# Attention loop of a two-layer trunk: TensorE issues weighted sums, transposes and then the scores two heads ahead

### What is the reference?

```python
# S = 256, G = 2 groups of R = 8 heads, Dh = 64, query blocks of 128
s_s = jnp.einsum('bqgrd,bqgnkd->bqgrnk', qb, ks) + bias_s
...
p_s = masked_softmax(s_s, mask_s)
o_s = jnp.einsum('bqgrk,bqgkd->bqgrd', p_s.astype(dt), vs.reshape(B, Q_BLOCK, G, n_sel_tok, Dh))
...
s_w = jnp.einsum('bqgrd,bkgd->bqgrk', qb, kw) + bias_w
p_w = masked_softmax(s_w, mask_w[:, None, None, :])
o_w = jnp.einsum('bqgrk,bkgd->bqgrd', p_w.astype(dt), vw)
...
o = (gates[:, :, 0, :, :, None] * o_cmp + gates[:, :, 1, :, :, None] * o_s
     + gates[:, :, 2, :, :, None] * o_w)
return o.reshape(B, S, N_HEADS * Dh) @ w_o
```

### What was edited?

In each step of the loop TensorE issues the same three groups of instructions in another order: before, the scores of step n + 2, the transposes of step n - 1, the weighted sums of step n - 3; after, the weighted sums, the transposes, the scores. The waits inside the three functions stay as they are, and so do the programs of the other engines and what follows the loop.

```diff
             for n in range(NA):
+                if n >= 3:
+                    weighted(n - 3)
+                if n:
+                    transposes(n - 1)
                 if n + 2 < NA:
                     scores(n + 2)
                 if n == 0:
                     compressed_scores(1)
-                if n:
-                    transposes(n - 1)
-                if n >= 3:
-                    weighted(n - 3)
                 if n in (3, 7):
                     compressed_probs(n // 4)
                 if n in (5, 9):
```

### What did one profiled run look like?

The page is one execution under the profiler, slowest core; times in us unless marked ns, Lnnn a source line. Parts: engine busy times, 40 slices in busy tenths (PEclk is TensorE's granted clock), DMA queues, the critical chain, the costliest instruction groups (busy, mean ns, idle before and its releaser), DMA issues.

```text
span 1584.0 us, 21582 instructions
## 1 busy us (share of the span) xinstructions
PE 1537.5 (97%) x8051; PEld 1301.1 (82%) x8051; DVE 1242.8 (78%) x1127; ACT 1029.9 (65%) x971; POOL 27.9 (2%) x39
## 2 busy tenths in 40 slices
PE   7899999999989799999999999999999999999997
PEld 7889999889978688888888888888888888888886
DVE  6864544567676688898898898898898899889886
ACT  5744444365465477777777777776776777777774
POOL 1000000010000100000000000000000000000000
PEclk9999999989889899999999999999999999999999
DMA  9559855455401489999999999999999999999970
GB/s 303 201 128 219 297 186 186 160 179 202 134 28 41 153 310 372 355 353 372 359 346 373 367 340 368 367 346 363 367 352 351 376 346 350 379 348 350 379 286 27
DMA packets 209374, 448.23 MB, mean 283 GB/s; under 512 B 9307, under 2 KB 53691, under 8 KB 209324
## 3 DMA queue, kind: packets, MB, share of 16 engines
q1 hardware_dynamic: 204780, 431.41, 76.7%
q0 software_dynamic: 4112, 15.34, 4.2%
q10 hardware_dynamic: 432, 0.79, 0.2%
HBM read 442.26 MB, written 5.24 MB: 283 GB/s over the span
## 4 chain that ended last, share of the span: by engine, by line
PE 89%; DVE 6%; ACT 2%; issue 1%; DMA 1%; SPq 1%; DVEq 0%; ACTq 0%
PE ps L1579 23%; PE ps L1581 23%; PE ps L1580 23%; PE ps L1608 4%; PE ps L1610 4%; PE ps L1609 4%; PE ps L2069 2%; DVE wlo L988 1%; DMA raw<-in_rg_w_in_dram 1%; PE ps L1953 1%; PE ps L1892 1%; PE ps L1597 1%; ACT whi L594 1%; PE ps L2042 1%; PE ps L2041 1%
## 5 line engine op out<-in xcount | busy, mean ns | idle before, releaser
L988 DVE TENSOR_TENSOR wlo<-raw,whi 128x2048 fp32r<-128x2048 f32 x409 | 931.9, 2281 | 241.4 <-ACT whi L594 239.1
L594 ACT ACTIVATE whi<-raw 128x2048 fp32r<-128x2048 f32 x409 | 780.0, 1909 | 359.9 <-PE ps L1581 258.0
L1579 PE MATMUL ps<-whi,xeh 128*128 128x512 f32 x896 | 359.1, 401 | 2.4 <-DVE xel L1451 2.4
L1581 PE MATMUL ps<-whi,xel 128*128 128x512 f32 x896 | 354.3, 395 | 0.0
L1580 PE MATMUL ps<-wlo,xeh 128*128 128x512 f32 x896 | 353.9, 395 | 0.0
L1581 PEld LDWEIGHTS ps<-whi,xel 128*128 128x128 f32 x896 | 168.5, 188 | 40.8
L1579 PEld LDWEIGHTS ps<-whi,xeh 128*128 128x128 f32 x896 | 168.4, 188 | 40.4 <-issue 2.6
L1580 PEld LDWEIGHTS ps<-wlo,xeh 128*128 128x128 f32 x896 | 168.6, 188 | 38.0
L1579 PE MATMUL ps<-whi,hth 128*128 128x512 f32 x448 | 178.5, 398 | 0.0
L1608 PE MATMUL ps<-xTh,whi 128*128 128x256 f32 x608 | 174.5, 287 | 3.3 <-ACT xrp L683 1.6
L1581 PE MATMUL ps<-whi,htl 128*128 128x512 f32 x448 | 177.2, 395 | 0.0
(11 more groups left out here) (303 smaller groups left out, 1494.2 us busy)
## 6 DMA issues: line engine op xcount, KB each, us to landing
raw<-in_moe_w_gu_dram SPq DMA_DIRECT2D x224, 1024.0 KB, 5.1
raw<-in_moe_w_down_dram SPq DMA_DIRECT2D x112, 1024.0 KB, 5.1
raw<-in_ffn_w_gu_dram SPq DMA_DIRECT2D x24, 1024.0 KB, 6.4
raw<-in_ffn_w_down_dram SPq DMA_DIRECT2D x12, 1024.0 KB, 5.0
raw<-in_rg_w_in_dram SPq DMA_DIRECT2D x8, 1024.0 KB, 13.1
raw<-in_ple_w_gate_dram SPq DMA_DIRECT2D x8, 1024.0 KB, 5.0
raw<-in_rg_w_out_dram SPq DMA_DIRECT2D x4, 1024.0 KB, 13.2
raw<-in_nsa_w_q_dram SPq DMA_DIRECT2D x4, 1024.0 KB, 5.4
```

Source lines behind the costliest of these rows:

```text
L594: nc.scalar.activation(whi[:, n % SPL, 0:width], raw[:, n % RAW, 0:width], ACT.Copy)\
L988: v.tensor_tensor(wlo[:, n % SPL, 0:width], raw[:, n % RAW, 0:width], whi[:, n % SPL, 0:width].bitcast(F32), ALU.subtract).then_inc(lo_don ...
L1579: mm(to, sh, mh_, start=start, stop=False)
L1581: return mm(to, sl, mh_, start=False, stop=stop)
```

### How long did it take before?

| | before |
|---|---|
| median of 3 runs | 1585.06 us |
| the profiled execution's own time | 1585.86 us |
| its span | 1584.0 us |
| TensorE busy in the span | 1537.5 us (97%) |
| VectorE busy | 1242.8 us (78%) |
| ScalarE busy | 1029.9 us (65%) |
| TensorE's share of the chain that ended last | 89% |
| mean granted TensorE clock | 0.982 |

### What happened to the run time?

The kernel with the change took 1576.26 us (median of 4 runs, 1575.58 to 1577.43) against 1585.74 us for the kernel before, run in the same comparison (1581.69 to 1586.55).

What follows compares the result with a forecast made beforehand. The prediction took TensorE to set the pace where the change acts; of at most 5.0 us of waiting it expected about two thirds back: 1585.06 - 3.4 = 1581.7 us, range 1577 to 1586.

Steps and rivals of the forecast that it cites:

- What bounds the loop: Loop, 454 to 494 us: TensorE sets the pace, busy 34.43 of 40.00 us; its 5.57 us idle is nearly all one wait.
- How the old order makes the wait: Loop: VectorE's copy waits for weighted sums issued last, leaving one iteration to copy, gather and evict; the new order gives almost two.
- The ceiling, "at most 5.0 us": Loop, 454 to 494 us: no instruction goes away, so only the scores' wait for VectorE, 5.0 us in 8 waits, can be gained.
- Two thirds of it back, 3.4 us: Loop: about two thirds of the scores' 5.0 us wait was expected back, 3.4 us.
- The expected new wait of the transposes for the exponentials: Blocks of 128 keys: VectorE and ScalarE near their limit, so part of the wait moves to the transposes; no separate size given.
- The way to the other side: Loop: late ScalarE delays scores behind transposes, 0.15 us over each of 32 heads, costing 5 us, for 1590 us; slower: chance 0.11.
- The gain reaches the end: Behind the loop: the products follow on TensorE, so the 3.4 us gain reaches the kernel's end, for 1581.7 us.

### Why the prediction had the right direction and too small a size

The main cause of the 9.5 us is the one that the prediction named. In each step of the loop TensorE makes scores (L1927), transposes the probabilities of an earlier step and makes weighted sums; VectorE copies the transposed probabilities out of PSUM and evicts the scores (L1357), which frees their bank. TensorE was ready for the next scores before their bank was free, because in VectorE's own program the eviction stands behind a copy that waited for the weighted sums TensorE had only just issued. With the scores moved to the end of the step the eviction has time for this, and the wait goes. By the rows of TensorE's weight loads (PEld) it was 8.4 us in the kernel before and 0.7 us after, 7.7 us less. With the scores moved alone the kernel took 1576.88 us, ratio 0.9943, and the wait was 0.2 us; with the sums and transposes swapped alone it took 1584.11 us, ratio 0.9989, the wait still 9.9 us. At a like clock the new order is worth 8.2 us, and about 1.5 us belong to a shorter stretch at the low granted clock. Rows of the two kernels from 422 to 500 us (in all, times, longest), before and then after:

```profile
PEld ps L1927 <- DVE nmx L1357: 8.4, 13, 1.0
```
```profile
PEld ps L1927 <- DVE nmx L1357: 0.7, 2, 0.4
```

Point by point:

- **What bounds the loop.** The prediction said TensorE, with its idle time nearly all one wait. That held: from 454 us on its matmul row is busy 34.43 of 40.00 us before, and 30.75 of 31.00 us after.
- **How the old order makes the wait.** It said that VectorE may copy only behind the last sums, and so has one step to copy, add up the branches (the gather) and evict. It held, if not shown for all of the wait: with a third buffer for the transposed probabilities, which frees the copy from the sums and moves nothing, the wait fell from 8.4 to 4.4 us in the profiled run, and the kernel took 1578.07 us. The rest of that wait was not taken apart.
- **The ceiling, "at most 5.0 us".** This step failed. It counted the wait of the matmul rows, and only from 454 to 494 us. The weight loads' row has 6.5 us in that stretch, and 8.4 us over the whole loop. The matmul rows hide a part because their ends are modelled: a group of sums with 1.00 us in its row lets the next scores follow 487.95 - 487.14 = 0.81 us after its start where nothing waits. The sums at 461.00 us could so have been followed by scores at 461.81; they came at 462.47, a gap of 0.66 us. The matmul row says 0.47 and the weight load's row 0.60.

```profile
487.14 1.00 PE L1953 MATMUL ps<-vn,PTs 128*128 128x64 f32 x8
487.95 0.48 PE L1927 MATMUL ps<-kdh,q 128*128 128x512 f32 x1
...
462.47 0.19 PEld L1927 LDWEIGHTS ps<-kdh,q 128*128 128x128 f32 x1 [0.60 <-DVE nmx L1357]
```

- **Two thirds of it back, 3.4 us.** This term was mis-sized too, and nothing had been given for the two thirds: the order's own part measured about 8 us. The expected new wait of the transposes for the exponentials in the short steps of 128 keys came to 0.2 us, though VectorE was 94% busy from 454 to 485 us; the sums waited 1.9 us for a copy instead. From step 6 of the loop's 32 on (its first product starts at 445.96 us before and at 444.99 us after), where both traces are at the full clock, the way to the output projection takes 497.52 - 445.96 = 51.56 us before and 488.76 - 444.99 = 43.77 us after, 7.8 us less. The scores' wait by the weight loads, from 446 us on, is 7.3 us before and 0.7 us after, 6.6 us less:

```profile
PEld ps L1927 <- DVE nmx L1357: 7.3, 11, 1.0
```
```profile
PEld ps L1927 <- DVE nmx L1357: 0.7, 2, 0.4
```

The other 1.2 us stand in no row of that wait. Steps in which nothing waits are also a little shorter in the new order: from sums to sums 488.94 - 487.14 = 1.80 us before, and from sums at 457.27 us to sums at 459.03 us 1.76 us after, for the same products. Over some 25 steps that is about 1 us, an estimate; no run tested it. A row before, then two after:

```profile
488.94 1.00 PE L1953 MATMUL ps<-vn,PTs 128*128 128x64 f32 x8
```
```profile
457.27 1.00 PE L1953 MATMUL ps<-vn,PTs 128*128 128x64 f32 x8
...
459.03 1.00 PE L1953 MATMUL ps<-vn,PTs 128*128 128x64 f32 x8
```

- **The clock was left out.** Up to step 6 the granted clock (the third figure from the end) is at its lower level for a while, less long in the kernel after; before and then after:

```profile
422.00:446.00 24.00, 22.91 (x111) 21.69 (x111) 10.57 (x51) 7.23 (x31) 0.00 (x0) 0.57 0.13 44
```
```profile
422.00:445.00 23.00, 20.57 (x116) 19.73 (x116) 11.61 (x53) 7.99 (x33) 0.00 (x0) 0.70 0.14 47
```

With the levels 0.50 and 1.00 that is 2 x 0.43 x 24 = 20.6 us at 1.2 GHz before and 2 x 0.30 x 23 = 13.8 us after. In this pair of profiles the way from the first scores to step 6 took 25.2 us before and 23.0 us after, 2.2 us less. Over the runs the part is smaller: four runs of the kernel before at a mean clock of 0.985 took 1584.6 us in the mean and eight at 0.982 took 1586.9 us, so 0.002 more, the usual distance between the two kernels, is worth about 1.5 us. At a like mean clock, 0.984, the kernel before took 1585.4 us (three runs) and those with the scores last, with or without the swap, 1577.2 us (four runs): 8.2 us are the order's own. The shorter low stretch does not come from the wait that went away: with the sums and transposes swapped alone, where the wait stayed, the mean clock from 422 to 446 us was 0.72 as well, as in the kernel after, and with the third buffer it was 0.57 as before. With one profile of each, whether an order shortens it at all stays open.
- **The way to the other side.** The forecast's loss was late exponentials, 0.15 us for each head. With the scores moved alone the transposes did come to wait for them, 4.1 us by the weight loads, but only 0.3 us by the matmuls, and the time was the same.
- **The gain reaches the end.** It said that the products behind the loop follow on TensorE. That held: 8.8 us at the output projection, 8.4 us at the end of the span.

The Trainium skill bears on both readings. Its page Perfetto Trace Analysis, section Identifying the Most-Contended Engine, says that the busy share of the matmuls is not a good measure of how close TensorE is to its limit, because pipelined matmuls look smaller in the trace, and names the busy share of the weight loads as one to use instead. The trace agrees: in the loop TensorE made 263 products in 40 us before and 248 in 31 us after, 1.22 times as many per us; the busy share of the matmul row rose by a factor of 1.15 (34.43 of 40.00 us to 30.75 of 31.00), that of the weight loads by 1.19 (31.13 of 40.00 us to 28.73 of 31.00). The same page, section Optimization Strategy, says that a gap repeating on the engine that should be saturated can mean too few buffers; the third buffer, which took such a gap from 8.4 to 4.4 us, agrees.

### What carries over to other kernels?

A wait can be set by what stands ahead of the awaited instruction in the other engine's program. Where TensorE stops again and again for an eviction, look at what the evicting engine is itself waiting for: here it was TensorE's own last group, and issuing the scores later in the step broke the ring; a third buffer for what is copied loosened it. Read TensorE's waits over the whole loop, and from the rows of the weight loads beside those of the matmuls. Where both rows of an instruction wait, the matmul row can say too little (6.2 us against 8.4 us here). Where only the weight loads wait, it can cost nothing: with the scores moved alone the weight loads of the transposes waited 4.1 us, their matmuls 0.3 us, and the time was that of the whole change. If the new order leaves slack on both sides, count all of the wait as gain.

### What did the runs show of the hardware?

The granted clock fell while TensorE's row was fully busy. In the kernel before it went from 1.00 to 0.50, from 2.4 to 1.2 GHz, during 64 products of 15 columns with little else, which began after 1.2 us of idle time; here in stretches of 2 us (the clock is the third figure from the end):

```profile
422.00:424.00 2.00, 1.40 (x13) 1.41 (x13) 1.44 (x10) 0.88 (x5) 0.00 (x0) 1.00 0.95 287
424.00:426.00 2.00, 2.00 (x18) 2.00 (x18) 0.00 (x0) 0.77 (x4) 0.00 (x0) 0.88 0.61 235
426.00:428.00 2.00, 2.00 (x11) 2.00 (x11) 0.92 (x3) 0.00 (x0) 0.00 (x0) 0.50 0.00 0
```

With 512-column products set between the narrow ones, behind the same 1.2 us of idle time, the clock stayed at 1.00 there, with TensorE busy 19.20 of 20.00 us from 420 to 440 us. But it fell later, from about 450 us, behind 10 us in which TensorE had been busy 6.89 us, and with the order of after behind 10 us in which it had been busy 8.47 us. The wide products put the low stretch off and made it shorter, 2 x 0.43 x 4 = 3.4 us with the order of before and 2 x 0.48 x 7 = 6.7 us with that of after, but they cost more than they gave: with the order of before 1596.37 us against 1586.11 us without them.

The clock also makes most of the scatter between runs of one kernel: the ten runs with the sums and transposes swapped lie between 1586.19 us at a mean clock of 0.981 and 1579.8 us at 0.987.
